# First input unit in two halves, second unit ahead of constants and level masks

## The edit

Unit 0 is loaded as two DMAs, blocks 0 to 3 of the contraction and blocks 4 to 7, the second counted on a semaphore of its own. Unit 1 is loaded after `x` and before `con`, and unit 2 between `con` and `lvl`. TensorE runs unit 0 with the contraction as the outer loop and the two row tiles inside, in two banks, and awaits the second half at block 4. VectorE awaits `lvl` at level 0 of the recurrence and no longer before it makes `dg0`.

```diff
--- before.py
+++ after.py
@@ -255,7 +255,7 @@
 
 
         in_con, in_lvl, in_sm = sem("in_con"), sem("in_lvl"), sem("in_sm")
-        in_xT, in_x = sem("in_xT"), sem("in_x")
+        in_xT, in_x, in_rest = sem("in_xT"), sem("in_x"), sem("in_rest")
         
         full = [[sem(f"full{l}_{s}") for s in range(RING + EXTRA)] for l in range(2)]
         mixed = [sem("mixed0")]
@@ -347,13 +347,17 @@
 
             sp.dma_start(hT[:, :, :], A["x_cols"]).then_inc(in_xT, 16)
             sp.dma_start(small[:, :], A["small"]).then_inc(in_sm, 16)
-            mix_unit(0, 0)
+            slot, words = slot_of(0, 0), WORDS[0][0]
+            sp.dma_start(ring[:, slot, 0:words // 2], evin[0][:, 0:words // 2]).then_inc(full[0][slot], 16)
+            sp.dma_start(ring[:, slot, words // 2:words], evin[0][:, words // 2:words]).then_inc(in_rest, 16)
             for t in range(NT):
                 sp.dma_start(x[:, t, :], A["x"][0, P * t:P * t + P, :]).then_inc(in_x, 16)
+            mix_unit(0, 1)
             sp.dma_start(con[:, :], A["con"]).then_inc(in_con, 16)
+            mix_unit(0, 2)
             sp.dma_start(lvl[:, :, :], A["lvl"]).then_inc(in_lvl, 16)
             for layer in range(2):
-                for v in range(1 - layer, MIX_UNITS[layer]):
+                for v in range((3, 0)[layer], MIX_UNITS[layer]):
                     if v >= RING:
                         sp.wait_ge(*emptied(layer, v - RING))
                     elif layer == 1:
@@ -449,8 +453,12 @@
             pe.wait_ge(hT_v, 4)
             pe.wait_ge(hT_a, 4)
             loaded(0, 0)
-            for t in range(NT):
-                last = rows_half(0, t, t)
+            w = wslot(0, 0, EVEN[0][1])
+            for k in range(KT):
+                if k == KT // 2:
+                    pe.wait_ge(in_rest, 16)
+                for t in range(NT):
+                    last = mm(bank[t][:, 0:EVEN[0][1]], hT[:, k, P * t:P * t + P], w[:, k, :], start=(k == 0), stop=(k == KT - 1))
             last.then_inc(mixed[0], 1)
 
             loaded(0, 1)
@@ -1232,7 +1240,6 @@
             root(8, 6, 2, 10, 2, (rw_ok, 1))
             dve.wait_ge(rw_ok, 1)
             dve.wait_ge(in_con, 16)
-            dve.wait_ge(in_lvl, 16)
             for t in range(NT):
                 ts(dg0[:, t, :], ident, st[:, 8 + t:9 + t], None, ALU.mult).then_inc(rw_ok, 1)
 
@@ -1332,6 +1339,8 @@
                 if v == 8:
                     v_.tensor_copy(aX[:, :, :], bank[0][:, :]).then_inc(lv_ok, 1)
                     return
+                if v == 0:
+                    dve.wait_ge(in_lvl, 16)
                 for t in range(NT):
                     ins = v_.copy_predicated(aT[:, t, :, :], lvl[:, v:v + 1, :].to_broadcast([P, HG, P]),
                                              bank[t][:, :].rearrange("p (h t) -> p h t", h=HG))
```

## The program it belongs to

```python
for layer in range(2):
    h = rmsnorm(x, mix_norm[layer])
    if layer == 0:
        proj = h @ w_in          # q, f, i, g | attention q, k, v | indexer q, k, weights
        x = x + concat(hgrn2_scan(q, k, v, log f), dsa_attention(...)) @ w_out
    else:
        x = x + odd_mixer(h)     # h @ w_in, causal conv, scan, gated norm, @ w_out
    h = rmsnorm(x, ffn_norm[layer])
    x = x + sum over 32 experts of gate_e * ((silu(h @ w1_e) * (h @ w3_e)) @ w2_e)
```

## Where the time went without the edit

| | |
|---|---|
| median of 3 runs | 1330.0 us (1328.52 to 1332.05) |
| the profiled execution | 1332.85 us, its span 1330.8 us |
| busy share of the span | PE 86%, PEld 48%, DVE 29%, ACT 16%, POOL 2% |
| mean granted TensorE clock | 0.973 |
| chain that ended last | DMA 44%, PE 42%, DVE 5% |
| bytes moved | 454.73 MB, mean 342 GB/s |

### Profiler output for the unedited kernel

The page is one execution under the profiler, slowest core; times in us unless marked ns, Lnnn a source line. Parts: engine busy times, 40 slices in busy tenths (PEclk is TensorE's granted clock), DMA queues, the critical chain, the costliest instruction groups (busy, mean ns, idle before and its releaser), DMA issues.

```text
span 1330.8 us, 19743 instructions
## 1 busy us (share of the span) xinstructions
PE 1144.9 (86%) x8325; PEld 633.7 (48%) x8325; DVE 382.0 (29%) x993; ACT 217.7 (16%) x435; POOL 24.2 (2%) x28
## 2 busy tenths in 40 slices
PE   7998899988787878778999999989988787877777
PEld 5666554543343434233787776454543433333342
DVE  4793451111111101111746653251111111101111
ACT  1313130110000000010324443030110000100000
POOL 0121000000000000000000000000000000000000
PEclk9998999999998999998999999999999989999998
DMA  9810479999999999999833325639999999999996
GB/s 388 366 64 0 162 311 411 425 427 429 428 427 429 428 427 430 427 427 426 362 127 127 127 93 231 244 119 409 426 428 428 428 430 427 429 428 428 428 427 286
DMA packets 32589, 454.73 MB, mean 342 GB/s; under 512 B 3616, under 2 KB 3744, under 8 KB 4896
## 3 DMA queue, kind: packets, MB, share of 16 engines
q1 hardware_dynamic: 32544, 454.08, 81.6%
HBM read 453.02 MB, written 1.05 MB: 341 GB/s over the span
## 4 chain that ended last, share of the span: by engine, by line
DMA 44%; PE 42%; DVE 5%; issue 1%; ACT 1%; SPq 0%; DVEq 0%
DMA extra<-in_moe_units 44%; PE bank L740 10%; PE bank L657 8%; PE bank L687 5%; PE bank L677 5%; PE bank L854 4%; PE bank L589 2%; PE bank L637 1%; PE bank L425 1%; PE bank L555 1%; PE bank L811 1%; PE bank L798 1%; DVE xT L1486 1%; PE bank L519 0%; DVE aT L1336 0%
## 5 line engine op out<-in xcount | busy, mean ns | idle before, releaser
L687 PE MATMUL bank<-hT,pgT 128*128 128x512 f32 x512 | 243.7, 619 | 0.0
L657 PE MATMUL bank<-ring,xT 128*32 128x256 f32 x2560 | 168.6, 405 | 61.9 <-DMA ring<-in_moe_units 47.9
L687 PEld LDWEIGHTS bank<-hT,pgT 128*128 128x128 f32 x512 | 95.3, 197 | 138.1 <-issue 119.7
L657 PEld LDWEIGHTS bank<-ring,xT 128*32 128x32 f32 x2560 | 81.1, 111 | 149.8 <-DMA ring<-in_moe_units 74.6
L1491 DVE TENSOR_TENSOR he<-sg,bank 128x128 f32<-128x128 f32 x64 | 18.4, 288 | 404.6 <-ACT sg L1022 404.6
L657 PE MATMUL bank<-extra,xT 128*32 128x256 f32 x1536 | 102.4, 410 | 34.6 <-DMA extra<-in_moe_units 34.6
L740 PE MATMUL bank<-h,ring 128*128 128x256 f32 x576 | 130.4, 382 | 0.0
L740 PEld LDWEIGHTS bank<-h,ring 128*128 128x128 f32 x576 | 107.3, 190 | 18.6 <-issue 5.1
L657 PEld LDWEIGHTS bank<-extra,xT 128*32 128x32 f32 x1536 | 51.6, 112 | 92.1 <-DMA extra<-in_moe_units 55.8
L1028 ACT ACTIVATE hT<-bank 128x512 f32<-128x512 f32 x64 | 38.2, 597 | 309.1 <-PE bank L677 309.1
L677 PE MATMUL bank<-extra,heT 128*32 128x512 f32 x512 | 68.7, 657 | 22.8 <-DMA extra<-in_moe_units 14.2
(11 more groups left out here) (295 smaller groups left out, 916.3 us busy)
## 6 DMA issues: line engine op xcount, KB each, us to landing
ring<-in_moe_units SPq DMA_DIRECT2D x112, 2048.0 KB, 34.4
extra<-in_moe_units SPq DMA_DIRECT2D x80, 2048.0 KB, 22.1
ring<-in_od_in_units SPq DMA_DIRECT2D x10, 2048.0 KB, 36.5
ring<-in_ev_in_units SPq DMA_DIRECT2D x5, 2048.0 KB, 28.5
ring<-in_od_out_units SPq DMA_DIRECT2D x4, 2048.0 KB, 7.7
ring<-in_ev_out_units SPq DMA_DIRECT2D x2, 2048.0 KB, 24.1
ring<-in_ev_in_units SPq DMA_DIRECT2D x1, 1296.0 KB, 9.0
hT<-in_x_cols SPq DMA_DIRECT2D x1, 1024.0 KB, 4.8
```

Of the source, the lines that this page charges most:

```text
L657: last = mm(bank[4 + e % 2][32 * j:32 * j + 32, 0:256], xT[:, 4 * part + k, CAP * e:CAP * e + CAP], w[:, k, :, 256 * (j // 2) + j % 2:256 ...
L687: last = mm(bank[2 * t + h][:, :], pgT[:, e, t, :], ys[:, e % 2, 512 * h:512 * h + 512], start=False, stop=closed)
```

## Timing with the edit

The kernel needs nearly the same time, 0.24% less.

| | before | changed |
|---|---|---|
| median | 1330.83 us (1328.52 to 1332.48, 14 runs) | 1327.48 us (1325.24 to 1329.56, 14 runs) |
| ratio | | 0.9976 (0.9968 to 0.9984) |
| span of the profiled execution | 1330.8 us | 1326.7 us |
| mean granted clock in it | 0.973 | 0.977 |

The ratio amounts to 3.2 us saved, with an interval from 2.1 to 4.3 us. Predicted were a saving of 2.0 us and a time of 1328.0 us.

A forecast was written before the change was run, and what follows sets the result against it. TensorE waits for DMA in the first 21 us, then TensorE's and VectorE's chain bounds the mixer and DMA the expert stages. Unit 1 starting 2.0 us earlier gives 1330.0 - 2.0 = 1328.0 us, range 1325.5 to 1331.0.

The forecast's parts named there:

- The first wait: Ahead of unit 0: TensorE starts at about 10.1 us, once hT is scaled, 0.65 us earlier; its 8.96 us of work stays.
- The second wait: Ahead of unit 1: loaded behind x, it lands at 18.0 us, before unit 0 ends at 19.1; the 1.36 us wait goes.
- The term that was mis-sized: Start of unit 1 on TensorE: 19.1 in place of 21.07 us, both waits together, 2.0 us saved.
- What moves back is hidden: Constants land near 19.6 us, diagonals about 1 us later but wanted only at 26 us; level masks needed past 60 us.
- The gain travels: Mixer and expert stages: the 2.0 us passes along TensorE's and VectorE's chain, which releases the DMA restart at 152.18 us.
- The danger named: TensorE-bound stage: one or two more low-clock stretches, 1.8 us per 20 us, ending about 1331.6 us; slower by over 0.3%: 0.04.

## Afterwards

### Why the prediction was right, and where its size was off

The main cause of the gain: TensorE no longer waits 1.36 us for the second unit of the input projection (unit 1), and starts the first one (unit 0) 0.75 us sooner, and the work behind it hangs on TensorE. The second half of unit 1 begins at 26.14 in place of 28.53 us, 2.39 us earlier, and so do the third and the fourth unit. The measured gain was 3.2 us (2.1 to 4.3), and in a second set of times of the same two kernels 2.4 us (0.9 to 3.9); both intervals hold the 2.39 us.

- **The first wait.** The forecast was a start at 10.1 us, 0.65 us earlier, once ScalarE had scaled `hT`. It was 10.00 us, right behind ScalarE's end at 9.9 us; with unit 0 in halves but the queue order of before it was 10.20 us, so that a tenth more or less is scatter. The forecast of unchanged work, 8.96 us, held to the digit.
- **The second wait.** The forecast let unit 1 land at 18.0 us; issued at 3.86 us and landing 14.3 us later, it landed near 18.2 us, still ahead of the end of unit 0 at 18.96 us. The 1.36 us went as forecast.
- **The term that was mis-sized.** The sum said 2.0 us, the stage shows 2.39 us. Of the rest, 0.1 us is the earlier start, and about 0.28 us comes from running without a wait between two units: the first product of unit 1 begins 0.17 us before the modelled end of unit 0 (18.79 against 18.96 us), and the first half of its products takes 7.07 in place of 7.17 us. The trace has the weights of unit 1 loaded from 18.52 us on, 0.27 us ahead of its first product, while unit 0 still ran; before, weight load and product both begin at 21.07 us. The Trainium skill, page "TensorE: Matmul & The Clock Gate", section "Architectural detail: the array is 16× 32×32, not 1× 128×128", says that the queue can pull weight loads ahead of products in flight; the trace agrees.
- **What moves back is hidden.** The forecast had the constants `con` land at 19.6 us and the diagonals that VectorE makes with them an unfelt 1 us later. `con` released VectorE at 19.91 us, the diagonals came 1.4 us later than before, and TensorE took them up at 25.70 us without a wait. The level masks, issued behind unit 2, landed at about 23.6 us and were first read at 84.4 us.
- **The gain travels.** The forecast let the lead pass through the mixer and, with the restart of the expert loads, through the expert stages. At 42 us the lead was 2.39 us, and a second pair of profiles still had 2.48 us at 107 us. The restart came at 148.38 and 148.33 us in the two profiles of the changed kernel, against 152.18 and 149.15 us before. From there to the end the eight profiled executions of all kernels took 1175.3 to 1178.6 us, a scatter larger than the lead, so that single executions can't show the lead at the end. Nor at the restart: the two profiled executions of the kernel before reach the mixer's output product at 145.25 and 142.22 us, because the stretches at half clock (1.2 in place of 2.4 GHz) differ. The times carry the claim, not the end of one span. That the first pair of spans differs by 4.1 us is therefore no measure of the change.
- **The danger named** was a loss of clock in a stage bound by TensorE. Such stretches did cost up to 1.7 us each (a group of products of 7.13 us took 8.80 us). Between 100 and 140 us the two executions of the kernel before had two and none of them, those of the changed kernel one each, and the times show no net loss.
- **What the forecast did not see.** It gave each part a price of its own, 0.65 us for the earlier start and 1.36 us for the wait, and took it for granted that unit 0 runs at full clock from its first product. With unit 0 in halves but the queue order of before nothing moved (second half of unit 1 at 28.67 us, time ratio 0.9993, interval 0.9984 to 1.0003), since the wait for unit 1 only grew from 1.36 to 2.05 us. With the new queue order but unit 0 in one load the wait went, but both profiled executions began unit 0 at half clock and took 11.07 and 10.71 us for it; the time was that of before within its interval (0.9999 and 0.9995). Three more warm-up products, added to that kernel, which filled the idle 1.0 us ahead of unit 0, gave 9.02 us for unit 0 and a ratio of 0.9989 (0.9978 to 1.0000). So the profiles say that the order pays where unit 0 starts at full clock; the times lean that way, but their intervals overlap. In the change both profiled executions had unit 0 at full clock from the start, with 0.4 to 0.6 us of idle time ahead of it.

Open: whether the halves make a start at half clock rarer. The times lean that way: the change gained 3.2 and 2.4 us and the new queue order alone 0.1 and 0.7 us, while at full clock in both they differ by 0.9 us at the second half of unit 1 (26.14 and 27.03 us); the intervals leave room for either. The profiles do not show it. Half clock came in two of two profiles with the new order alone and in none of three with unit 0 in halves, but in these three the clock had risen before the warm-up ended (nine products in 3.67 to 3.95 us in place of 4.00), that is, before the halves had any part in it. And the kernel before, with 1.09 and 1.20 us of idle time ahead of unit 0, started it at full clock twice, so that the length of the idle time alone does not decide it. Open too is whether the clock adds anything to the 2.39 us on average; the intervals are too wide for that.

### What to carry to other kernels

Where two loads are awaited one after the other, the later arrival sets the gain, so price a faster first load by when the second one lands. Here the faster first load alone gained nothing, the earlier second load alone 1.5 us in the one profile where the first unit ran at full clock, and both together 2.39 us. A load queue in fixed order is best sorted by when each item is first wanted; here 1176 KB of constants and masks ahead of the second unit made it land at 21.0 in place of 18.2 us. For changes of 2 us in a kernel where two single executions differed by 5 us, compare the positions of the same instruction in two traces before the first stretch at half clock, and take the end only from many times.

### What the runs showed of the hardware

A wait can hide a slow clock. After the same nine warm-up products of 4.0 us and an idle time of 1.0 to 1.2 us, TensorE ran the next unit at 2.4 GHz in two profiles (8.96 us) and at 1.2 GHz for its first 3.5 to 4 us in two others (10.71 and 11.07 us). In the kernel before, by estimate, 1.36 us of such a loss of 2.1 us would have fallen into the wait for unit 1; with the wait removed it all shows.

The warm-up itself runs mostly at the lower clock: its products follow each other 0.43 us apart, against 0.23 us for the same product in a later run of eleven (2.54 us). The Trainium skill, page "TensorE: Matmul & The Clock Gate", section "What's actually happening", says that "the default state is throttled, and activity releases the throttle", at a point that varies by half a microsecond either way. The profiles agree that the clock starts low and rises under work, but the point varied more than that: the work began at 5.7 to 5.9 us each time, and the clock rose at about 9.2 us in two executions, at about 11 us behind twelve products in another, and at 14 to 15 us in the two executions of the new order alone, where 1.0 us of idle time lay between.
